# A recurrent block that reads its conv taps from PSUM, and an attention block whose first part ends earlier

### Which function is being tuned?

```python
def rglru_mixer(x, w_in, conv_w, conv_b, gate_w, gate_b, a_param, w_out):   # width 1280 = 10 blocks of 128
    y_br, x_br = jnp.split(x @ w_in, 2, axis=-1)
    y_br = jax.nn.gelu(y_br)
    xc = causal_dwconv(x_br, conv_w, conv_b)                                  # 4 taps
    ...
    r_gate, i_gate = g[0], g[1]                                               # sigmoid(block-wise xc @ gate_w + gate_b)
    log_a = -LRU_C * r_gate * jax.nn.softplus(-a_param.astype(jnp.float32))
    a = jnp.exp(log_a)
    mult = jnp.sqrt(-jnp.expm1(2.0 * log_a))
    bterm = mult * i_gate * xc.astype(jnp.float32)
    _, h = lax.associative_scan(combine, (a, bterm), axis=1)                  # h = a * h_before + bterm
    return (h.astype(x.dtype) * y_br) @ w_out

def nsa_mixer(x, w_in, cmp_pos, cmp_w1, cmp_b1, cmp_w2, w_out):
    proj = x @ w_in                                                           # q, three pairs of k and v, gates
    k_cmp = compress(kv[0, 0], cmp_pos[0], cmp_w1[0], cmp_b1[0], cmp_w2[0])   # gelu(blocks @ w1 + b1) @ w2
    v_cmp = compress(kv[0, 1], cmp_pos[1], cmp_w1[1], cmp_b1[1], cmp_w2[1])
    # for each block of queries: softmax over compressed blocks, over the top-8 selected blocks
    # (chosen by the compressed branch's weights) and over a window of 512; the three are gated and summed
    return o @ w_out
```

### Which lines change?

- Recurrent block: the copy of x into a padded buffer is gone. ScalarE writes only the last tap (with bias) into one of four `l_xc` buffers, and VectorE adds the other three taps straight from PSUM; the second half takes its first columns from the first half's PSUM pair. A column `carry` hands the scan's state from half to half. x has PSUM pairs 0 and 1; r, i and y share pairs 2 and 3. In a pass the next conv stands ahead of the scans, and output tiles stand after y, on pairs 0 and 1. Norm tiles 2 and 3 come after the first x tile.
- Attention, first part: the compression weights, the tables and the query rows are loaded ahead, partly during the FFN before; `wtok` and the key rows are loaded later in the ring. Four of 16 value tiles stay, and the four query tiles of steps 0 and 1 are made here.
- Attention, second part: twelve value tiles are fills of the first query tile's steps, emptied by ScalarE; in that query tile ScalarE also empties the transposed selections and outputs (VectorE before).
- Buffers are laid out anew for this (two gaps, `ghb` partly over `KVs`, `oTq` over `wtok`).

```diff
         order.append((what, a, b, pair))
     o = 0
     for n in range(LN + 1):
-        if n >= 1:
+        if n == 0:
             for u in range(2):
-                tile("r", n - 1, u, 0)
-                tile("i", n - 1, u, 1)
-                if 6 <= n <= 8:
-                    for _ in range(3 if n < 8 else 2):
-                        tile("o", 0, o, o % 2)
-                        o += 1
+                tile("x", 0, u, u)
+                tile("y", 0, u, 2 + u)
+            continue
         if n < LN:
-            for i, what in enumerate(("x", "y")):
-                for u in range(2):
-                    tile(what, n, u, 2 * i + u)
+            for u in range(2):
+                tile("x", n, u, u)
+        for u in range(2):
+            tile("r", n - 1, u, 2)
+            tile("i", n - 1, u, 3)
+        if n < LN:
+            for u in range(2):
+                tile("y", n, u, 2 + u)
+        if 6 <= n <= 8:
+            for _ in range(6 if n < 8 else 4):
+                tile("o", 0, o, o % 2)
+                o += 1
     for i in range(16):
...
     for n in range(LN + 1):
         m = n - 1
+        if n < LN:
+            for u in range(2):
+                if n == 0 and u == 1:
+                    norm_scalar(K, act, s, 0, 2)
+                    norm_scalar(K, act, s, 0, 3)
+                U = s * 2 * LN + 2 * n + u
+                act.wait_ge(K.l_tile, lru_done(s, "x", n, u))
+                if n >= 2:
+                    act.wait_ge(K.l_ix, U - 3)
+                e.activation(out=K.l_xc[(2 * n + u) % 4][:], in_=K.pair[u], func=AF.Identity, scale=K.lvec[:, n, 3:4], bias=K.lvec[:, n, 4:5]).then_inc(K.l_tap, 1)
         if n >= 1:
             for u in range(2):
                 U = s * 2 * LN + 2 * m + u
@@ -443,9 +472,7 @@
                     act.wait_ge(K.lcstep, 13)
                     if m >= 1:
                         act.wait_ge(K.l_hy_done, U - 1)
-                        if u == 0:
-                            act.wait_ge(K.l_scan, U)
-                    e.activation(out=to[u][:], in_=K.pair[g], func=AF.Tanh, scale=0.5, bias=K.lgb[:, m, g:g + 1]).then_inc(K.l_tanh, 1)
+                    e.activation(out=to[u][:], in_=K.pair[2 + g], func=AF.Tanh, scale=0.5, bias=K.lgb[:, m, g:g + 1]).then_inc(K.l_tanh, 1)
             for u in range(2):
                 U = s * 2 * LN + 2 * m + u
                 act.wait_ge(K.l_tanh, 2 * U + 1)
@@ -453,31 +480,16 @@
                     act.wait_ge(K.l_ixm, U - 1)
                 e.activation(out=K.l_m[u][:], in_=K.l_r[u][:], func=AF.Exp, scale=K.lca[:, m, 1:2], bias=K.lca[:, m, 1:2]).then_inc(K.l_asq, 1)
                 e.activation(out=K.l_r[u][:], in_=K.l_r[u][:], func=AF.Exp, scale=K.lca[:, m, 0:1], bias=K.lca[:, m, 0:1]).then_inc(K.l_a, 1)
-        if n < LN:
-            for u in range(2):
-                U = s * 2 * LN + 2 * n + u
-                ps = K.pair[u]
-                act.wait_ge(K.l_tile, lru_done(s, "x", n, u))
-                if n >= 1:
-                    act.wait_ge(K.l_conv, 3 * (U - 2) + 3)
-                    act.wait_ge(K.l_halo, s * LN + n)
-                e.activation(out=K.l_xpad[u][:, 3:3 + HT], in_=ps, func=AF.Identity).then_inc(K.l_evac, 1)
-                if n >= 1:
-                    act.wait_ge(K.l_ix, U - 1)
-                e.activation(out=K.l_xc[u][:], in_=ps, func=AF.Identity, scale=K.lvec[:, n, 3:4], bias=K.lvec[:, n, 4:5]).then_inc(K.l_tap, 1)
-        if n >= 1:
             for u in range(2):
                 U = s * 2 * LN + 2 * m + u
                 act.wait_ge(K.l_asq, U + 1)
                 e.activation(out=K.l_m[u][:], in_=K.l_m[u][:], func=AF.Sqrt, scale=-0.25, bias=K.quarter[:]).then_inc(K.l_mult, 1)
         if n < LN:
             for u in range(2):
-                U = s * 2 * LN + 2 * n + u
-                act.wait_ge(K.l_conv, 3 * U + 3)
+                act.wait_ge(K.l_conv, lru_conv(s, n, u))
                 if n >= 1:
                     act.wait_ge(K.l_tile, lru_done(s, "i", m, u))
-                e.activation(out=K.l_xcb[u][:], in_=K.l_xc[u][:], func=AF.Identity).then_inc(K.l_cast, 1)
+                e.activation(out=K.l_xcb[u][:], in_=K.l_xc[(2 * n + u) % 4][:], func=AF.Identity).then_inc(K.l_cast, 1)
             for u in range(2):
                 k = 2 * n + u
                 act.wait_ge(K.l_tile, lru_done(s, "y", n, u))
@@ -491,24 +503,28 @@
 def lru_vector(K, dve, s):
     e = dve.e
-    def conv(n):
-        for u in range(2):
-            U = s * 2 * LN + 2 * n + u
+    def conv(n, u):
+        ps, xc = K.pair[u], K.l_xc[(2 * n + u) % 4]
+        at = lru_conv(s, n, u) - (3 if u == 0 else 6)
+        dve.wait_ge(K.l_tap, s * 2 * LN + 2 * n + u + 1)
+        for back in (1, 2, 3):
+            w = K.lvec[:, n, 3 - back:4 - back]
             if u == 1:
-                dve.wait_ge(K.l_evac, U)
-                if n >= 1:
-                    dve.wait_ge(K.l_conv, 3 * (U - 2) + 3)
-                e.tensor_copy(out=K.l_xpad[1][:, 0:3], in_=K.l_xpad[0][:, HT:HT + 3]).then_inc(K.l_halo, 1)
-                dve.wait_ge(K.l_halo, s * LN + n + 1)
+                dve.wait_ge(K.l_conv, at)
+                e.scalar_tensor_tensor(out=xc[:, 0:back], in0=K.pair[0][:, HT - back:HT], scalar=w, in1=xc[:, 0:back], op0=ALU.mult, op1=ALU.add).then_inc(K.l_conv, 1)
+                at += 1
             else:
-                dve.wait_ge(K.l_padz, s + 1)
-            dve.wait_ge(K.l_evac, U + 1)
-            dve.wait_ge(K.l_tap, U + 1)
-            for j, k in enumerate((2, 1, 0)):
-                dve.wait_ge(K.l_conv, 3 * U + j)
-                e.scalar_tensor_tensor(out=K.l_xc[u][:], in0=K.l_xpad[u][:, k:k + HT], scalar=K.lvec[:, n, k:k + 1],
-                                       in1=K.l_xc[u][:], op0=ALU.mult, op1=ALU.add).then_inc(K.l_conv, 1)
+                dve.wait_ge(K.l_conv, at)
+            e.scalar_tensor_tensor(out=xc[:, back:HT], in0=ps[:, 0:HT - back], scalar=w, in1=xc[:, back:HT], op0=ALU.mult, op1=ALU.add).then_inc(K.l_conv, 1)
+            at += 1
+    def intake(m, u):
+        U = s * 2 * LN + 2 * m + u
+        dve.wait_ge(K.l_tanh, 2 * U + 2)
+        dve.wait_ge(K.l_conv, lru_conv(s, m, u))
+        e.scalar_tensor_tensor(out=K.l_ig[u][:], in0=K.l_ig[u][:], scalar=1.0, in1=K.l_xc[(2 * m + u) % 4][:], op0=ALU.add, op1=ALU.mult).then_inc(K.l_ix, 1)
     def resid(G, b):
         tt, mp = b // 4, b % 4
@@ -526,40 +542,35 @@
         dve.wait_ge(K.l_mult, U + 1)
         dve.wait_ge(K.l_ix, U + 1)
         e.tensor_tensor(out=ig[:], in0=ig[:], in1=K.l_m[u][:], op=ALU.mult).then_inc(K.l_ixm, 1)
-        if u == 0:
-            init = 0.0
-        else:
-            dve.wait_ge(K.l_scan, U)
-            init = K.l_r[0][:, HT - 1:HT]
         dve.wait_ge(K.l_a, U + 1)
         dve.wait_ge(K.l_ixm, U + 1)
-        e.tensor_tensor_scan(out=r[:], data0=r[:], data1=ig[:], initial=init, op0=ALU.mult, op1=ALU.add).then_inc(K.l_scan, 1)
+        if u == 1:
+            dve.wait_ge(K.l_carry, s * LN + m + 1)
+        e.tensor_tensor_scan(out=r[:], data0=r[:], data1=ig[:], initial=(0.0 if u == 0 else K.carry[:]), op0=ALU.mult, op1=ALU.add).then_inc(K.l_scan, 1)
         dve.wait_ge(K.l_scan, U + 1)
+        if u == 0:
+            e.tensor_copy(out=K.carry[:], in_=r[:, HT - 1:HT]).then_inc(K.l_carry, 1)
         dve.wait_ge(K.l_gelu, U + 1)
         if m >= 8:
             dve.wait_ge(K.l_tile, lru_done(s, "o", 0, 15))
         e.tensor_tensor(out=K.l_hy[m % 8][:, usl(u)], in0=r[:], in1=K.l_y[(2 * m + u) % 3][:], op=ALU.mult).then_inc(K.l_hy_done, 1)
...
     o = 0
     for n in range(LN + 1):
+        for u in range(2):
+            if n == 0 and u == 1:
+                norm_vector(K, dve, s, 0, 2)
+                norm_vector(K, dve, s, 0, 3)
+            if n < LN:
+                conv(n, u)
+            if n >= 1:
+                intake(n - 1, u)
         if n >= 1:
             for u in range(2):
-                U = s * 2 * LN + 2 * (n - 1) + u
-                dve.wait_ge(K.l_tanh, 2 * U + 2)
-                dve.wait_ge(K.l_conv, 3 * U + 3)
-                e.scalar_tensor_tensor(out=K.l_ig[u][:], in0=K.l_ig[u][:], scalar=1.0, in1=K.l_xc[u][:], op0=ALU.add, op1=ALU.mult).then_inc(K.l_ix, 1)
                 if 6 <= n <= 8:
                     for _ in range(3 if n < 8 else 2):
                         resid(0, o)
                         o += 1
-        if n < LN:
-            conv(n)
-        if n >= 1:
-            for u in range(2):
                 scan(n - 1, u)
...
     [("kv", c4, tt) for c4 in (2, 3) for tt in range(NTT)] + [("kk", c, tt) for c in (2, 3) for tt in range(NTT)] + \
-    [("hid", 1, 0), ("hid", 1, 1)] + [("v", t16, 0) for t16 in range(16)] + \
-    [("w2", 0, 0), ("w2", 1, 0)] + [("gt", h, 0) for h in range(2)]
+    [("hid", 1, 0), ("hid", 1, 1)] + [("v", t16, 0) for t16 in range(4)] + [("w2", 0, 0), ("w2", 1, 0)] + \
+    [("gt", h, 0) for h in range(2)] + [("q", k, j) for k in range(2) for j in range(2)]
```

(150 more changed lines are left out.)

78 lines of the change are left out of this document (36 added, 42 removed).

### What does the profiler show before the change?

One profiled execution on the slowest core, in us unless ns is written; L12 is line 12 of the kernel. 1 busy time (PEld: TensorE's weight loads), 2 busy tenths in 40 slices (PEclk: granted clock), 3 DMA queues, 4 the chain that ended last, 5 costly groups with the idle time before them and its releaser, 6 DMA issues.

```text
span 4776.9 us, 68906 instructions; the slowest of 8 cores (4755.8 to 4776.9 us)
## 1 busy us (share of the span) xinstructions
PE 3967.4 (83%) x25268; PEld 1938.0 (41%) x25268; DVE 2632.7 (55%) x4026; ACT 2247.5 (47%) x2318; POOL 265.4 (6%) x484
## 2 busy tenths in 40 slices
PE   4676999977788897999855769999777888879997
PEld 1232444423555563444312224444335555534443
DVE  4656555642755534565656665556437554345656
ACT  5755423232667793322356543332335677843232
POOL 0000000011000000000000000000110000000000
PEclk9787999988999998999977889999889999989998
DMA  4110322131212102212341102221322121022121
GB/s 98 24 22 9 49 41 40 29 48 29 32 25 31 24 13 44 47 31 43 76 100 22 22 9 49 43 37 29 50 31 32 25 29 27 10 49 45 27 49 71
DMA packets 82456, 180.55 MB, mean 38 GB/s; under 512 B 11656, under 2 KB 16008, under 8 KB 81360
## 3 DMA queue, kind: packets, MB, share of 16 engines
q0 software_dynamic: 64480, 142.38, 19.0%
q1 hardware_dynamic: 17648, 33.75, 2.4%
HBM read 301.67 MB, written 16.78 MB: 67 GB/s over the span
## 4 chain that ended last, share of the span: by engine, by line
PE 65%; DVE 17%; issue 8%; ACT 7%; DMA 3%; DVEq 1%; POOL 0%; ACTq 0%; SPq 0%; POOLq 0%
PE pp L660 26%; PE pp L670 13%; PE pp L1214 4%; PE pp L1235 3%; PE pp L428 3%; DVE xn L286 3%; PE pp L1255 2%; DVE l_xc L510 2%; PE pp L1212 2%; PE pp L844 2%; DVE l_r L536 2%; PE pp L1253 1%; PE pp L866 1%; DMA n_wch<-nsa_wch 1%; PE pp L269 1%
## 5 line engine op out<-in xcount | busy, mean ns | idle before, releaser
L660 PE MATMUL pp<-xn,f_win 128*128 128x512 bf16 x6144 | 1330.0, 379 | 0.2 <-DMA f_win<-ffn_win 0.2
L1282 ACT ACTIVATE n_pT<-pp 128x1024 bf16<-128x1024 f32 x888 | 871.1, 1024 | 341.6 <-PE pp L1214 97.5
L660 PEld LDWEIGHTS pp<-xn,f_win 128*128 128x128 bf16 x6144 | 601.4, 98 | 727.0 <-issue 3.4
L734 DVE SCALAR_TENSOR_TENSOR f_ac<-f_apad,fvec,f_ac 128x1024 f32<-128x1024 f32 x384 | 493.1, 1284 | 643.6 <-ACT f_ac L692 622.5
L689 ACT ACTIVATE f_apad<-pp 128x1024 f32<-128x1024 f32 x192 | 197.0, 1026 | 1157.7 <-PE pp L660 1157.7
L670 PE MATMUL pp<-f_act,f_wo 128*128 128x512 bf16 x3072 | 684.5, 384 | 53.9 <-DVE hT L722 30.6
L722 DVE TENSOR_TENSOR hT<-hT,pp 128x1024 f32<-128x1024 f32 x384 | 465.6, 1220 | 163.9 <-PE pp L670 163.3
L670 PEld LDWEIGHTS pp<-f_act,f_wo 128*128 128x128 bf16 x3072 | 300.9, 99 | 429.9 <-issue 79.1
L1214 PE MATMUL pp<-n_QA,n_KA 128*128 128x512 bf16 (+3 forms) x1280 | 356.4, 351 | 25.9 <-ACT n_pT L1282 10.7
L1235 PE MATMUL pp<-n_Vaug,n_pT 128*128 128x65 bf16 x6592 | 343.9, 195 | 25.0 <-DVE n_otmp L1367 15.5
L1235 PEld LDWEIGHTS pp<-n_Vaug,n_pT 128*128 128x128 bf16 x6592 | 300.2, 99 | 149.2 <-issue 42.6
(11 more groups left out here) (163 smaller groups left out, 3961.9 us busy)
## 6 DMA issues: line engine op xcount, KB each, us to landing
f_win<-ffn_win POOLq DMA_DIRECT2D x96, 512.0 KB, 5.2
n_wch<-nsa_wch POOLq DMA_DIRECT2D x144, 256.0 KB, 3.8
f_wo<-ffn_wout POOLq DMA_DIRECT2D x96, 256.0 KB, 6.0
hT<-xT SPq DMA_DIRECT2D x8, 2048.0 KB, 30.0
outT<-xn SPq DMA_DIRECT2D x8, 2048.0 KB, 9.8
l_win<-lru_win POOLq DMA_DIRECT2D x20, 512.0 KB, 5.9
l_wo<-lru_wout POOLq DMA_DIRECT2D x20, 256.0 KB, 6.4
n_W<-nsa_w POOLq DMA_DIRECT2D x4, 1024.0 KB, 13.4
```

What stands on the lines that cost most here:

```text
L660: mm = e.matmul(ps[:, tsl(t)], lhsT=K.f_win[a % 2][:, kc, col:col + 128], rhs=K.xn[:, kc, tsl(tt)], start=(kc == 0), stop=(kc == KC - 1))
L734: e.scalar_tensor_tensor(out=K.f_ac[k % 3][:], in0=K.f_apad[j % 2][:, c + u * HT:c + (u + 1) * HT], scalar=K.fvec[:, L, j, c:c + 1], in1=K ...
L1282: e.activation(out=K.pT[ch.n % 3][:], in_=K.pair[ch.n % 2], func=AF.Exp).then_inc(K.c_exp, 1)
```

### How fast was the old version?

| what | value |
|---|---|
| time, median of 3 runs | 4774.77 us (4773.79 to 4775.64) |
| the profiled execution: its time, span of its slowest core | 4777.99 us, 4776.9 us |
| spans of the 8 cores | 4755.8 to 4776.9 us |
| busy: TensorE, VectorE, ScalarE, GpSimd | 83%, 55%, 47%, 6% of the span |
| the chain that ended last: TensorE, VectorE, issue, ScalarE, DMA | 65%, 17%, 8%, 7%, 3% |
| 1005 to 1130 us (attention's first part, first sequence): TensorE busy | 104.2 of 125 us |
| 1130 to 1178 us (from it to the first selection): TensorE busy | 18.0 of 48 us |
| 1178 to 1270 us (most of the first query tile's four steps): TensorE, VectorE, ScalarE busy | 70.9, 72.0, 58.3 of 92 us |
| first to last query projection before the first score, and on to that score's exp (1148.8 to 1165.4 us) | 16.6 us |

### What was predicted before the run?

ScalarE's own 22.4 us was taken to bound a plain recurrent pass. Savings of 73 us (recurrent block) and 69 (attention) a sequence, 2 x 142 = 284, gave 4491 us, stated as 4500 for longer hand-overs; range 4440 to 4570.

### What happened to the run time?

The kernel now needs 4.5% less time.

The changed kernel takes 4552.2 us (median of 4 runs, 4550.4 to 4575.1) against 4774.8 us (median of 3): 223 us less. The ratio is 0.9545, with a 95% interval of 0.9507 to 0.9583. The profiled execution has a span of 4550.2 us.

A forecast was written before the change was run, and what follows sets the result against it.

The forecast's parts named there:

- the recurrent passes: Recurrent block: ScalarE's own work sets the pass; plain passes save 45 us and passes with output tiles 24 us a sequence.
- attention's first part: Attention's first part: a shorter weight wait, moved value tiles and earlier query tiles save 67.7 us a sequence.
- the start of a sequence: Recurrent block, under the norms: an earlier start saves 4 us a sequence.
- the first query tile: Attention's second part: twelve value tiles are paid back against relief of VectorE, net nothing or 3 us gained a sequence.
- the three passes with output tiles: Recurrent block: these passes go from 45.2 us to about 37 with output tiles at the end, 24 us saved a sequence.
- seven plain passes: Recurrent block: passes without output tiles go from 29.9 to 23.5 us, 6.4 saved in each of seven, 45 us.
- The weight chunk that TensorE waited for: Attention's first part: the 23.4 us wait behind the large loads goes almost wholly, 22 us saved a sequence.
- the twelve value tiles: Twelve of sixteen leave attention's first part, saving 20.7 us; in the first query tile some 7 hide, 14 load TensorE.
- from the last value tile to the first query tile: Attention's first part: of 20.8 us up to the first query matmul 2.8 stay, 17 saved a sequence.
- From the first query tile to the first exp: Attention's first part: the four query tiles need 7 instead of 16.6 us; 8 saved, one chunk arriving late.
- VectorE's relief of 3.7 us a step: First query tile: VectorE, which leads there, gives 3.7 us of work a step to ScalarE.
- The strongest way to lose that I named: Recurrent block: x PSUM pairs held until the last tap lengthen passes by 6 us; with dear value tiles, 4830 us; slower 0.02.

### Why was the prediction right, and where it was off?

I forecast 4500 us (4440 to 4570), faster; it came to 4552, faster, inside the range but near its upper end. Of 284 us forecast, 223 came. The two large terms, the recurrent passes and attention's first part, came out at 65 of 69 and 63 of 68 us a sequence. Two small terms, the start of a sequence and the first query tile, had the wrong sign, and errors inside the large ones partly cancelled.

The main cause of the outcome is that waits went out of two places, in nearly equal parts. With the recurrent part of the change alone the kernel took 4660 us, 114 to 117 us of the 223; the rest goes to attention. In the recurrent block ScalarE now works almost without a wait: in a plain pass (one without output tiles) its waiting fell from 6.9 to 0.4 us by the new order of the three queues with its buffers, and its work from 23.1 to 21.0 us by the two removed copies. In attention loads are asked for earlier. That is read from the traces; no run put these loads back alone.

- **Recurrent passes: forecast 69 us a sequence, measured 65.** The forecast was that ScalarE's own work would set the pass, and it does: it is busy for 98% of it. From first to last scan the time fell from 306.2 to 240.9 us. One ScalarE instruction more per x tile cost 16 us a sequence, about a quarter of the 65; the rest, by subtraction, hangs on the order, by which the next tap and conv run beside the gates. With the tap and the conv put back to their old places on ScalarE and VectorE (TensorE's order kept) all 65 us were gone: 305.4 us. That the sum came so near is partly luck:
  - A plain pass went from 29.9 to 21.4 us and not to the 23.5 forecast. I took ScalarE's work before as 24.5 us a pass, from a stretch of 40 us that is no whole number of passes; over three whole passes it is 23.1, so 21.0 stay and not 22.4.
  - I took 45.2 us for each of the three passes with output tiles, though only one had been read. The three took 46.7, 45.2 and 37.8 us and now take 38.2, 38.0 and 32.4: 21 us saved, where I had said 24.
  - I counted seven plain passes. Between first and last scan only four gained the full 8.4 to 9.0 us (34.6 together), and the scans behind the output tiles gained 1.6. The first pass gains its 8.4 us from its first tanh eviction to its scan, which lies ahead of the first scan and so counts in the start below.
- **VectorE reading the taps from PSUM: no cost was put on it, and it had none.** The conv instruction took 1277 ns from PSUM and 1284 from the SBUF copy. The Trainium skill (VectorE: DVE Perf Modes, "Why PSUM operands drop a tier") says that an fp32 operand in PSUM is held to the 1x rate; the trace agrees in that this fp32 instruction already ran no faster from SBUF.
- **The start of a sequence: forecast 4 us gained, measured 6 lost.** This step failed. I took the earlier first x tile for an earlier start. But norm tiles 2 and 3 went behind that tile and the first y tile in TensorE's queue (and behind the first tap and conv in the other two), and everything after needs all four norms: first normalised column to first scan went from 67.5 to 73.7 us, and from 58.4 to 64.3. With the four norms put first again, and nothing else changed, it took 59.6 and 51.2 us and the kernel 4525 to 4529 us. So the place of the norms throws away 13 to 14 us a sequence. The 7 to 8 us that are left as a gain are those of the first pass itself, named above: up to its first tanh eviction the kernel with the norms first took 45.5 us and the kernel before 45.1, so an earlier start gave nothing. Against the forecast this is a miss of about 20 us over both sequences.
- **Attention's first part: forecast 67.7 us a sequence, measured 62.9.** The weight chunk that TensorE waited for came after 5.0 instead of 23.4 us (18.4 saved; I had said 22), the twelve value tiles took 20.7 us with them, and from the last value tile to the first query tile 4.4 instead of 20.9 us pass (16.5; I had said 17). In those 20.9 us GpSimd had asked for the tables, zeroed a buffer for 5.2 us and asked for the query rows and weights, all of which now happens earlier. From the first query tile to the first exp 13.0 instead of 18.3 us pass (5.3; I had said 8), because a weight chunk is asked for late and takes 4.9 us. One saving I had not listed: the 32 matmuls right behind the long wait took 9.2 us before and 7.1 after.
- **The first query tile: forecast nothing to 3 us gained, measured 9.2 lost.** This step failed too. I set 14 us of value tiles in the steps against VectorE's relief of 3.7 us a step, as if the relief were saved time. With all value tiles back in the first part the stage, from its first exp to the first query projection that VectorE empties, took 97.9 us, against 106.0 before and 115.2 in the changed kernel: without the fills the rest of the change in this stage is worth 8.1 us, and the fills cost 17.3, so that only 3.3 us of them hid where I had said 7. VectorE's work fell from 81.2 to 67.7 us, or 3.4 a step, but a step without value tiles only from 22.5 to about 22 us. TensorE has 96.0 of the 115.2 us to do, which leaves little room for 20.7 us of fills; that it also hands scores and exps back and forth with ScalarE is seen in its waits, but no run separates the two. The value tiles, moved out of one place where TensorE was fully busy, were nearly as dear in the other: the move is worth 3.3 us a sequence.

The strongest way to lose that I named was longer passes because an x pair is held until the last tap. That chain appeared only with the tap and the conv back in their old places: there the x tiles waited for the conv and the gates for the x tiles, and a pass took about 29 us, no more than the 29.9 of before.

### What carries over to other kernels?

Where two engines take turns, first count what each has to do over whole passes: the busiest one's work, not the sum of the hand-overs, is what a better order can reach. Here a plain pass lost 6.5 us of ScalarE's waits by the order and 2.1 us of its work by the two removed copies. A tile moved ahead in one queue moves something else back; before calling it an early start, look for what stands behind it and who waits for that. Fill work does not simply vanish in a stage where its engine has gaps: with TensorE busy for 76% of the first query tile, 17.3 of 20.7 us of fills were paid all the same, and relieving VectorE, the busiest engine there before, gave little back.

### What did the runs show of the hardware?

- TensorE's granted clock, as a mean share of the full one, rose in the recurrent block with the same matmuls packed closer: 0.78 over three plain passes before (TensorE busy 55.8 of 89.9 us), 0.86 with one more ScalarE instruction over each x tile (56.2 of 72.0), 0.90 in the changed kernel (54.7 of 65.5). The busy share alone doesn't tell the clock: with tap and conv put back to their old places it was 0.84 at 56.1 of 87.5 us.
- Right behind the 23.4 us wait for a weight chunk, 32 matmuls of 512 columns took 9.19 us at a mean clock of 0.76, against 7.07 us at 1.00 where the wait was 5.0 us. Removing that wait thus gave back 2.1 us more than its own length. The Trainium skill (TensorE: Matmul & The Clock Gate, "What's actually happening") has two states, 1.2 and 2.4 GHz, set by how busy the array has been; the trace agrees in that single matmuls of 512 columns took 379 ns in the median and 631 at most among these 32, and a mean such as 0.76 is then a mixture of the two.
- A VectorE conv instruction on one to three columns of 128 partitions took 0.22 us, so taking the border between the halves from PSUM costs three of them, 0.65 us a pass, beside six of 1.28 us.
